# When the next head's first product may start: waiting for two of the sample updates in place of all of them

## The chip, the cores and the metric

One core of a Trainium2 chip runs the whole kernel. Its engines work side by side and are kept in step by semaphores: TensorE (PE; its weight loads are PEld), VectorE (DVE), ScalarE (ACT), GpSimd (POOL) and SyncE (SP), which issues most of the transfers. TensorE writes its products into eight banks of PSUM, numbered 0 to 7. The metric is the device time of one execution, the median of several runs, in microseconds (us).

## The reference, cut to what matters

The kernel computes one step of a decoder layer for 512 prompt tokens and 8 sample sequences of 4 tokens each: normalisation, one input projection, two token mixers side by side, merge, output projection, and a mixture of 32 experts. The change lies in the second mixer, gated linear attention with 4 heads. For each head it runs this over chunks of 32 tokens (over the 4 tokens of a sequence for the samples):

```python
def step(s, inp):
    q_c, k_c, v_c, a_c = inp
    cum = jnp.cumsum(a_c, axis=1)
    q_t = q_c * jnp.exp(cum)
    k_t = k_c * jnp.exp(-cum)
    inter = jnp.einsum('bthk,bhkv->bthv', q_t, s)
    att = jnp.where(causal, jnp.einsum('bthk,bshk->bhts', q_t, k_t), 0.0)
    intra = jnp.einsum('bhts,bshv->bthv', att, v_c)
    last = cum[:, -1]
    k_end = k_c * jnp.exp(last[:, None] - cum)
    s_new = s * jnp.exp(last)[..., None] + jnp.einsum('bshk,bshv->bhkv', k_end, v_c)
    return s_new, inter + intra
```

The line for `s_new`, taken for the 8 sample sequences, is the *sample update* of which this document speaks: a small product on TensorE and a multiply-add on VectorE. After the last head comes `o_g = rms_norm(o_g, o_norm_g) * silu(og_g)`; the product that makes `og_g` is the *output gate*.

## The kernel before, in words

Every engine has a program of its own, written out by hand, and it runs in that order; an instruction that waits holds all that stand behind it on its engine. The heads run one after the other (`for h in range(GH)`, h = 0 to 3, `GH` = 4), and then the output gate in four rounds `u`.

**A head on TensorE.** First comes the query product, `product(3, ...)`: 16 products of 128 x 272, 32 rows in the trace, into banks 6 and 7 (`product(w, ...)` writes the banks 2w and 2w + 1). Then `turned(h - 1, 4)` turns the last normalised tile of the head before, into bank 3. Then the key product, `product(2, ...)`, goes into banks 4 and 5. Values, decayed keys and four tiles of 128 tokens (`for i in range(PT)`) follow. In tile 2 stands the first round of sample updates, `sample_updates(0)`, behind tile 3 the second, `sample_updates(1)`, each with four small products, for j in `SAMPLE_ORDER` = (2, 3, 0, 1), product j into bank 4 + j. They end the head.

**The same on VectorE.** `samples_advanced(r)` (line 1560) takes the four products of a round out of their banks in the same order, and each adds 1 to the semaphore `state_s_new`. So this counts 8 to a head (`DEC_B` = 8), and at a head's end the last four are those of round 1. Behind them VectorE works on the last tile of outputs: `variance(4)` (line 1529), a power on POOL (line 743), `finish(4)` (line 1537), which adds to `on_ready`. Then it begins the next head's gate (line 1495 on) and scales the queries (line 1511) and the keys (lines 1513 and 1515) by it as soon as their products are done.

**The waits in question.** Before the query product of heads 1 to 3 TensorE waits until `state_s_new` is 8h, so until all updates of the head before are out of their banks. Behind the last head it waits until it is 32. The gate's first product (4 products, 8 rows in the trace) goes into bank 4, and its second, in front of which the last tile's turn stands, into bank 5.

**What comes behind.** The output gate, the merge gates and the two branches run on TensorE until about 723 us, then the output projection, the router and the experts. SyncE issues the expert weights as buffers come free; the last of the first nine loads wait for the router's products and the gathered rows.

Of the kernel before, what the change touches and what calls it, by code (L numbers as in the profile page):

```python
# [16 lines left out]
SEQ, DEC_B, DEC_T = 512, 8, 4  # L17
# [14 lines left out]
GH, GDK, GDV = 4, 128, 256  # L32
# [78 lines left out]
def layer_kernel(nc, x_prompt, x_sample, c_prompt, c_sample, cache_k, cache_v, state_gla, page_table,  # L111
# [4 lines left out]
    with ExitStack() as ctx:  # L116
# [3 lines left out]
        def sem(name):  # L120
            return ctx.enter_context(nc.semaphore(name))
# [56 lines left out]
        def s(name):  # L178
            if name not in S:
                S[name] = sem(name)  # L180
            return S[name]
# [70 lines left out]
        def landed(pe, n):  # L252
            pe.wait_ge(slot_sem[SLOT_ORDER[n]], stream[n][0])
            if isinstance(stream[n][1], tuple):
                paged = [m for m in PAGED.values() if SLOT_ORDER[m] == SLOT_ORDER[n] and m <= n]
                pe.wait_ge(page_sem[SLOT_ORDER[n]], 16 * PAGES // 4 * len(paged))
# [115 lines left out]


        TURNS = [0, PT, 1, 2, 3]
        SAMPLE_ORDER = (2, 3, 0, 1)
        place_of = {i: n for n, i in enumerate(TURNS)}

        mergedT, m_a, m_b = carve(2176 + KD * NT, KD * NT, 2 * NT, 2 * NT)
# [52 lines left out]
        class GatePairing:  # L431


            k, h, banks, low, high = KD, H4, (4, 5, 6), slice(0, H4), slice(H4, KD)
# [125 lines left out]
        def _(sp):  # L560
            sp.dma_start(x_tok[0:NS, PT, :], x_sample.rearrange("b t d -> (b t) d")).then_inc(s("x_in"), 16)
            sp.dma_start(x_tok[:, 0:PT, :], x_prompt[0].rearrange("(i p) d -> p i d", p=P)).then_inc(s("x_in"), 16)
            for n, (_, pieces, _) in enumerate(stream):
                if previous(n) is not None:
                    sp.wait_ge(*stream[previous(n)][2])
                if SLOT_ORDER[n] == EXTRA:
                    sp.wait_ge(s("hat_tr"), KD)
                if n == AFTER_SPARE:
                    sp.wait_ge(s("p_pv"), 2 * PAIRS * PT // 2)
                    sp.wait_ge(s("pv_s"), 2 * PAGES // 2)  # L570
                if isinstance(pieces, tuple):
                    sp.wait_ge(s("small_tables_in"), 16)
                    load_pages(sp, n, pieces, range(0, 8, 2), slot_sem)
                else:
                    for dst, src in pieces:
                        sp.dma_start(dst, src).then_inc(slot_sem[SLOT_ORDER[n]], 16)
# [261 lines left out]
        def _(act):  # L838
# [16 lines left out]
            for i, (_, T) in enumerate(TILES):  # L855
                last = act.activation(sq_junk[i][0:T, :], x_tok[0:T, i, :], ACT.Square, accum_out=var1[0:T, i:i + 1])
# [368 lines left out]
        def _(dve):  # L1225
# [190 lines left out]
            for z in range(UNITS + 4):  # L1416
# [10 lines left out]
                if z < UNITS:  # L1427
                    p, i = z // PT, z % PT
                    c = 32 + 8 * (z % 2)
                    n = P * (i + 1)  # L1430
# [12 lines left out]
                if 1 <= z <= UNITS:  # L1443
                    y = z - 1
                    c = 34 + 8 * (y % 2)
                    n = P * (y % PT + 1)
# [46 lines left out]
            for h in range(GH):  # L1493
# [60 lines left out]
                    dve.scalar_tensor_tensor(new, old, decay[:, c:c + 1], ps[:, 4 + c % 4, 0:GDV], ALU.mult, ALU.add)                       .then_inc(s("state_new"), 1)  # L1554

                def samples_advanced(r):
                    for n, j in enumerate(SAMPLE_ORDER):
                        b = 4 * r + j
                        dve.wait_ge(s("us_ps"), DEC_B * h + 4 * r + n + 1)
                        dve.scalar_tensor_tensor(state_s[:, b, :], state_s[:, b, :], decay[:, NCH + b:NCH + b + 1],  # L1560
                                                 ps[:, 4 + b % 4, 0:GDV], ALU.mult, ALU.add).then_inc(s("state_s_new"), 1)
# [3 lines left out]
                for i in range(PT):  # L1565
                    before = {1: 0, 2: 2, 3: 3}.get(i)
                    if before is not None:
                        variance(before)
                    dve.wait_ge(s("att_ps"), PT * h + i + 1)
                    masked(i, P, const("chunk_causal"), P * (i % 2))  # L1570
                    if i == 1:
                        masked(PT, NS, const("seq_causal"), 2 * P)
                    dve.wait_ge(s("u_ps"), PT * h + i + 1)
                    advanced(CPT * i)
                    if before is not None:
                        finish(before)
                    for c in range(CPT * i + 1, CPT * i + CPT):
                        advanced(c)
                    if i == 1:
                        dve.wait_ge(s("kend_ready"), h + 1)  # L1580
                        dve.tensor_tensor(kend_m, bc(kend[:, 4, :].unsqueeze(1), [P, 2, P]),
                                          bc(const("seq_pick").unsqueeze(2), [P, 2, P]), ALU.mult).then_inc(s("kend_m"), 1)
                        variance(1)
                        finish(1)
                    if i >= 2:
                        if i == 3 and h == GH - 1:
                            weights_mixed(OUT_GATE, 0)
                        samples_advanced(i - 2)
# [350 lines left out]
        def _(pe):  # L1939
            def mm(out, lhsT, rhs, start, stop, **k):  # L1940
                return pe.matmul(out, lhsT, rhs, start=start, stop=stop, **k)  # L1941

            def product(w, lhs, rhs, K, rows=P):

                for half in range(2):
                    for k in range(K):
                        last = mm(ps[0:rows, 2 * w + half, 0:HALF], lhs(k), rhs(k)[:, HALF * half:HALF * half + HALF], k == 0, k == K - 1)
                return last

            def turn(out, v):  # L1950
                n = v.shape[0]
                return pe.transpose(out, v, ident[0:n, 0:n])  # L1952
# [244 lines left out]
            for z in range(1, UNITS + 3):  # L2197
# [17 lines left out]
                if z >= 3:  # L2215
# [9 lines left out]
                    for j in range(i + 1):  # L2225
                        for o in range(2):
                            h = 2 * p + o
# [46 lines left out]
            def turned(h, n):  # L2274

                pe.wait_ge(s("on_ready"), 5 * h + n + 1)
                if 5 * h + n:
                    pe.wait_ge(s("og_T"), 5 * h + n)
                for a in range(2):
                    last = turn(ps[:, 3, P * a:P * a + P], on_[:, P * a:P * a + P])  # L2280
                last.then_inc(s("on_tr"), 1)
# [3 lines left out]
            for h in range(GH):  # L2285
# [3 lines left out]
                wk = grid(w[:, KD * P:2 * KD * P], KD)  # L2289
                wv = grid(w[:, 2 * KD * P:], KD)  # L2290
                if h:
                    pe.wait_ge(s("state_s_new"), DEC_B * h)
                product(3, lambda k: wq[:, k, :], lambda k: hT[:, k, :], KD).then_inc(s("qk_ps"), 1)
                if h:
                    turned(h - 1, 4)
                product(2, lambda k: wk[:, k, :], lambda k: hT[:, k, :], KD).then_inc(s("qk_ps"), 1)
                if h:
                    pe.wait_ge(s("og_T"), 5 * h)
# [5 lines left out]
                pe.wait_ge(s("qkt_ready"), h + 1)  # L2304
                def sample_updates(r):
                    pe.wait_ge(s("state_new"), NCH * h + CPT * (r + 2) + CPT)
                    for j in SAMPLE_ORDER:
                        rows = slice(NS * j, NS * j + NS)
                        mm(ps[:, 4 + j, 0:GDV], kend_m[rows, r, :], v_g[rows, 4, :], True, True).then_inc(s("us_ps"), 1)

# [16 lines left out]
                for i in range(PT):  # L2327
                    t0, n = P * i, place_of[i]
# [57 lines left out]
                           skip_group_check=True).then_inc(s("inter"), 1)  # L2386
                sample_updates(1)

            pe.wait_ge(s("state_s_new"), DEC_B * GH)

            first, last = token_half

# [7 lines left out]
            def operands(b, u, whole, mix):  # L2400

                w0, w1 = b.block(2 * u), b.block(2 * u + 1)
                return ((w0[:, b.low, :], lambda k: whole[:, k, first]), (b.mix(u), lambda k: mix(1, k)),
                        (w0[:, b.high, :], lambda k: whole[:, b.h + k, first]), (w0[:, b.low, :], lambda k: mix(2, k)),
                        (w1[:, b.low, :], lambda k: mix(0, k)), (w0[:, b.high, :], lambda k: whole[:, b.h + k, last]),
                        (w1[:, b.high, :], lambda k: mix(3, k)))

            def step_product(b, u, j, ops):

                if j == 1:  # L2410
                    pe.wait_ge(*b.step("mixed", u, 2))
                elif j == 2:
                    pe.wait_ge(*b.step("kept", u, 1))
                elif j == 3:
                    pe.wait_ge(*b.step("mixed", u, 3))
                    pe.wait_ge(*b.step("sums", u, 1))
                elif j == 5:
                    pe.wait_ge(*b.step("mixed", u, 4))
                    pe.wait_ge(*b.step("sums", u, 2))
                elif j == 6:  # L2420
                    pe.wait_ge(*b.step("sums", u, 3))
                half_product(b, j, *ops[j])

            every_token = lambda m, k: hT_mix[:, m, k, :]
            for u in range(GH):
                landed(pe, OG[u])
                ops = operands(OUT_GATE, u, hT, every_token)
                for j in range(7):
                    if u and j == 0:
                        pe.wait_ge(*OUT_GATE.step("sig", u - 1, 1))  # L2430
                    elif u and j == 1:
                        pe.wait_ge(*OUT_GATE.step("sums", u - 1, 4))
                    elif u and j == 4:
                        pe.wait_ge(*OUT_GATE.step("sums", u - 1, 5))
                    elif j == 1:
                        turned(GH - 1, 4)
                        pe.wait_ge(s("hT_mixed"), 4)
                    step_product(OUT_GATE, u, j, ops)
# [287 lines left out]
```

## Time and profile before

| what | us |
|---|---|
| three timed runs, median | 1300.35 |
| three timed runs, lowest to highest | 1300.03 to 1301.06 |
| the profiled execution, device time | 1299.43 |
| its span, first to last instruction | 1297.4 |
| TensorE busy in the span | 1165.5 |
| VectorE busy | 524.7 |
| ScalarE busy | 225.0 |
| GpSimd busy | 230.4 |

The profile is of one execution, and its times count from the first instruction. It has a page of totals and a trace that can be asked for any stretch. In a timeline a bracket behind a row is the idle time of that engine before it, with what ended it; a row without one followed the row before it closely. Matmul ends are modelled, so rows of TensorE can overlap by some tenths of a microsecond. A single product is two rows here. The mean granted clock of TensorE over the span is 0.979 of full speed, where 1.00 is 2.4 GHz.

### The profile page before, as it was taken

The page shows a single profiled execution, that of the slowest core. Times are in us where ns is not written, and L with a number is a line of the kernel's source. Part 1 is how long each engine was busy: PE and PEld are TensorE (multiplying, and loading weights), DVE is VectorE, ACT ScalarE, POOL GpSimd, SP SyncE. Part 2 cuts the span into 40 slices and gives each one's busy share as a digit, 9 for nine tenths or more (in the row PEclk, how much of TensorE's full clock was granted, in tenths as well). Part 3 has the DMA queues.
Part 4 walks back from the last instruction along what each step waited for, and adds up shares of the span by engine and source line. Part 5 has one row for each costly group of instructions (what it writes and reads, how often), then busy time and mean ns, then how long its engine had stood idle before and what let it go on. Part 6 is the DMA issues. An engine that isn't in the chain of part 4 may idle for free.

```text
span 1297.4 us, 20453 instructions
## 1 busy us (share of the span) xinstructions
PE 1165.5 (90%) x7849; PEld 735.6 (57%) x7849; DVE 524.7 (40%) x1094; ACT 225.0 (17%) x506; POOL 230.4 (18%) x279
## 2 busy tenths in 40 slices
PE   3999998999999989999999997999978788778796
PEld 2344443465667658888888455656544354444463
DVE  3398966524253554454454447221211111111112
ACT  4122225431222321201100222000000000000000
POOL 2432344200010411430000101111111101111001
PEclk9999999999999999999999996999999989999999
DMA  9997999998253434215433727999999999999994
GB/s 354 372 283 280 356 378 386 378 379 323 70 166 104 126 106 115 57 38 139 122 130 130 267 63 235 420 415 417 411 420 420 417 416 419 417 414 418 415 414 167
DMA packets 118392, 368.15 MB, mean 284 GB/s; under 512 B 12604, under 2 KB 58573, under 8 KB 98966
## 3 DMA queue, kind: packets, MB, share of 16 engines
q1 hardware_dynamic: 93408, 304.44, 60.5%
q0 software_dynamic: 21328, 55.24, 13.8%
q10 hardware_dynamic: 3558, 7.13, 1.8%
q8 instruction: 66, 1.08, 0.3%
q14 instruction: 32, 0.26, 0.1%
HBM read 354.61 MB, written 22.36 MB: 291 GB/s over the span
## 4 chain that ended last, share of the span: by engine, by line
PE 65%; DMA 23%; SPq 4%; DVE 3%; issue 2%; ACT 2%; DVEq 0%; ACTq 0%; POOLq 0%
PE ps L1941 62%; DMA hx<-in_w_exp_gate 10%; DMA ring<-in_w_exp_gate 6%; DMA ring<-in_w_exp_up 4%; PE ps L1952 3%; SPq L583 2%; SPq L588 1%; DMA ring<-in_cache_v 1%; DMA work<-in_x_prompt 1%; DMA ring<-in_cache_k 1%; DMA h_rows<-ring 1%; DVE work L1560 0%; SPq L554 0%; DVE work L1896 0%; SPq L556 0%
## 5 line engine op out<-in xcount | busy, mean ns | idle before, releaser
L1941 PE MATMUL ps<-ring,work 128*64 128x256 f32 (+4 forms) x2064 | 295.5, 438 | 42.0 <-DMA ring<-in_w_exp_up 16.6
L1941 PEld LDWEIGHTS ps<-ring,work 128*64 128x64 f32 (+2 forms) x2064 | 157.9, 139 | 161.6 <-issue 84.0
L1941 PE MATMUL ps<-hx,ring 128*128 128x272 f32 x928 | 218.2, 397 | 7.6 <-DVE work L1560 7.6
L1941 PE MATMUL ps<-ring,hx 128*32 128x256 f32 (+3 forms) x1232 | 209.3, 458 | 7.1 <-ACT hx L879 3.6
L1941 PEld LDWEIGHTS ps<-hx,ring 128*128 128x128 f32 x928 | 177.7, 192 | 45.8 <-issue 6.6
L1941 PEld LDWEIGHTS ps<-ring,hx 128*32 128x32 f32 (+1 forms) x1232 | 108.1, 139 | 94.3 <-issue 75.7
L1941 PE MATMUL ps<-work 128*32 128x256 f32 (+12 forms) x1186 | 134.0, 398 | 21.0 <-DVE work L1255 10.0
L1941 PE MATMUL ps<-hx,work 128*64 128x256 f32 (+2 forms) x784 | 114.3, 412 | 22.0 <-DMA hx<-in_w_exp_up 9.2
L1894 DVE TENSOR_TENSOR work<-work,ps 128x256 f32<-128x256 f32 x32 | 13.5, 421 | 251.1 <-ACT work L1200 251.1
L800 POOL DMA_INDIRECT out<-work x32 | 50.5, 1578 | 328.5 <-DVE work L1906 328.5
L1941 PEld LDWEIGHTS ps<-hx,work 128*64 128x64 f32 (+2 forms) x784 | 69.5, 144 | 66.9 <-issue 29.5
L1941 PEld LDWEIGHTS ps<-work 128*32 128x32 f32 (+6 forms) x1186 | 59.2, 144 | 76.6 <-issue 58.8
L1200 ACT ACTIVATE work<-ps 128x256 f32<-128x256 f32 x32 | 12.3, 383 | 415.1 <-PE ps L1941 415.1
L1952 PE MATMUL ps<-cst,work 128*128 128x128 f32 (+4 forms) x349 | 58.6, 296 | 15.2 <-DMA hx<-in_shape_table 5.0
L1316 DVE STREAM_TRANSPOSE ring<-ring 128x4096 f32<-128x4096 f32 x15 | 66.3, 4433 | 6.7 <-DMA ring<-in_cache_k 6.6
L1906 DVE SCALAR_TENSOR_TENSOR work<-ps,work 128x512 f32<-128x512 f32 x32 | 24.0, 751 | 107.3 <-PE ps L1941 107.3
L1952 PEld LDWEIGHTS ps<-cst,work 128*128 128x128 f32 (+4 forms) x349 | 46.0, 182 | 37.4 <-issue 20.0
L1941 PE MATMUL ps<-work,ring 128*128 128x272 f32 (+2 forms) x296 | 61.1, 356 | 0.7 <-ACT ring L1156 0.7
L1941 PEld LDWEIGHTS ps<-work,ring 128*128 128x128 f32 (+1 forms) x296 | 49.5, 186 | 12.1 <-issue 2.7
L1482 DVE TENSOR_TENSOR work<-ps,work 128x272 f32<-128x272 f32 x60 | 26.3, 439 | 55.3 <-PE ps L1941 55.2
L1941 PE MATMUL ps<-ring 128*32 128x512 f32 (+1 forms) x248 | 46.4, 515 | 0.0
L556 POOL DMA_DIRECT2D ring<-in_cache_v x64 | 35.3, 552 | 48.7 <-issue 45.4
(333 smaller groups left out, 932.4 us busy)
## 6 DMA issues: line engine op xcount, KB each, us to landing
ring<-in_w_exp_gate SPq DMA_DIRECT2D x21, 2048.0 KB, 40.8
ring<-in_w_exp_down SPq DMA_DIRECT2D x42, 1024.0 KB, 39.2
ring<-in_w_exp_up SPq DMA_DIRECT2D x21, 2048.0 KB, 40.7
ring<-in_w_ada SPq DMA_DIRECT2D x12, 2048.0 KB, 17.4
hx<-in_w_exp_gate SPq DMA_DIRECT2D x11, 2048.0 KB, 41.1
hx<-in_w_exp_up SPq DMA_DIRECT2D x10, 2048.0 KB, 39.3
work<-in_w_exp_down SPq DMA_DIRECT2D x20, 1024.0 KB, 39.3
ring<-in_cache_v SPq DMA_DIRECT2D x64, 256.0 KB, 9.7
```

Of the source, the lines that this page charges most:

```text
L556: eng.dma_start(slot(n)[:, AW * q:AW * q + AW], src).then_inc(sems[SLOT_ORDER[n]], 16)
L583: sp.dma_start(weights_at(p, m), src).then_inc(weights_sem(p, m)[0], 16)
L588: sp.dma_start(grid(down_at(p), 2)[:, h, :], src[:, h, :]).then_inc(landing, 16)
L800: pool.indirect_dma_start(y_rows, bass.IndirectOffsetOnAxis(ap=index, axis=0), ye[r], None, bounds_check=2 * SEQ - 1, oob_is_err=False, co ...
L1200: act.activation(hid[par], ps[:, 2 + par, 0:256], ACT.Silu).then_inc(s("hid_gate"), 1)
L1316: dve.transpose(slot(n), slot(n)).then_inc(s("page_tr"), 1)
L1482: dve.tensor_tensor(dst, ps[:, b.banks[bank], 0:HALF], other, ALU.add).then_inc(b.sem("sums"), 1)
L1894: dve.tensor_tensor(hid[par], hid[par], ps[:, 2 + par, 256:512], ALU.mult).then_inc(s("hid"), 1)
L1906: dve.scalar_tensor_tensor(ye[r], ps[:, 4 + par, :], weight, g2h, ALU.mult, ALU.mult).then_inc(s("ye_ready"), 1)
L1941: return pe.matmul(out, lhsT, rhs, start=start, stop=stop, **k)
L1952: return pe.transpose(out, v, ident[0:n, 0:n])
```

## The change

Three waits on `state_s_new` are changed and two are added. Before the query product of heads 1 to 3 TensorE now waits until it is 8h − 2: the two updates of the last round whose products lie in banks 6 and 7, which the query product writes. The wait for 8h stands in front of the key product, behind the turn. Behind the last head the wait is for 29 in place of 32, one update of the last round. The wait for 32 stands in front of the last tile's turn, ahead of the gate's second product. In the last head alone, the order of the updates in both rounds becomes 0, 1, 2, 3, on TensorE and on VectorE, so that the first one is that of bank 4.

```diff
-        SAMPLE_ORDER = (2, 3, 0, 1)
+        SAMPLE_ORDER = [(2, 3, 0, 1)] * (GH - 1) + [(0, 1, 2, 3)]
...
                 def samples_advanced(r):
-                    for n, j in enumerate(SAMPLE_ORDER):
+                    for n, j in enumerate(SAMPLE_ORDER[h]):
...
                 if h:
-                    pe.wait_ge(s("state_s_new"), DEC_B * h)
+                    pe.wait_ge(s("state_s_new"), DEC_B * h - 2)
                 product(3, lambda k: wq[:, k, :], lambda k: hT[:, k, :], KD).then_inc(s("qk_ps"), 1)
                 if h:
                     turned(h - 1, 4)
+                    pe.wait_ge(s("state_s_new"), DEC_B * h)
                 product(2, lambda k: wk[:, k, :], lambda k: hT[:, k, :], KD).then_inc(s("qk_ps"), 1)
...
                 def sample_updates(r):
                     pe.wait_ge(s("state_new"), NCH * h + CPT * (r + 2) + CPT)
-                    for j in SAMPLE_ORDER:
+                    for j in SAMPLE_ORDER[h]:
...
-            pe.wait_ge(s("state_s_new"), DEC_B * GH)
+            pe.wait_ge(s("state_s_new"), DEC_B * GH - 3)
...
                     elif j == 1:
+                        pe.wait_ge(s("state_s_new"), DEC_B * GH)
                         turned(GH - 1, 4)
                         pe.wait_ge(s("hT_mixed"), 4)
```

No instruction is added or taken away on any engine, and apart from the order of the last head's updates none changes its place. On TensorE, at the start of head 1, the rows L1952 are the turn and the x16 behind it is the key product:

```order
 L1952 MATMUL ps<-cst,work 128x128 [waits og_T,on_ready]
 L1952 MATMUL ps<-cst,work 128x128
-L1941 MATMUL ps<-hx,ring 128x272 x16
+L1941 MATMUL ps<-hx,ring 128x272 [waits state_s_new]
+L1941 MATMUL ps<-hx,ring 128x272 x15
 L1941 MATMUL ps<-ring,hx 32x256 [waits og_T]
 L1941 MATMUL ps<-ring,hx 32x256 x7
```

Only the wait for all eight updates has come in, at the key product's first row; heads 2 and 3 read the same. On TensorE behind the last head, the first two rows are the gate's first product, L1952 is the last tile's turn, and the row behind it begins the gate's second product:

```order
 L1941 MATMUL ps<-hx,ring 128x272 [waits slot1_landed,state_s_new]
 L1941 MATMUL ps<-hx,ring 128x272 x3
-L1952 MATMUL ps<-cst,work 128x128 [waits og_T,on_ready]
+L1952 MATMUL ps<-cst,work 128x128 [waits og_T,on_ready,state_s_new]
 L1952 MATMUL ps<-cst,work 128x128
 L1941 MATMUL ps<-hx,ring 128x272 [waits gate_mixed,hT_mixed]
```

Here the turn has taken up the wait for all 32 updates, beside the two that it had; the first product's wait names the same semaphore as before, with the lower number.

## Rows read from the trace of the kernel before

**Rows 1.** The page: span, and busy us (share) xinstructions of each engine.

```profile
span 1297.4 us, 20453 instructions
PE 1165.5 (90%) x7849; PEld 735.6 (57%) x7849; DVE 524.7 (40%) x1094; ACT 225.0 (17%) x506; POOL 230.4 (18%) x279
```

**Rows 2.** Timeline of TensorE: start us, us, engine line op, out<-in, xcount [idle before<-releaser].

```profile
267.04 1.16 PE L1941 MATMUL ps<-work,gk 128*128 128x272 f32 x4 [1.01 <-ACT work L1016]
...
324.01 7.57 PE L1941 MATMUL ps<-hx,ring 128*128 128x272 f32 x32 [1.82 <-DVE work L1560]
331.42 0.38 PE L1952 MATMUL ps<-cst,work 128*128 128x128 f32 x2
...
380.56 9.26 PE L1941 MATMUL ps<-hx,ring 128*128 128x272 f32 x32 [1.82 <-DVE work L1560]
...
430.86 7.57 PE L1941 MATMUL ps<-hx,ring 128*128 128x272 f32 x32 [1.82 <-DVE work L1560]
...
475.13 0.44 PE L1952 MATMUL ps<-cst,work 128*128 128x128 f32 x2 [0.99 <-DVE work L1537]
...
479.44 2.99 PE L1941 MATMUL ps<-hx,ring 128*128 128x272 f32 x8 [2.15 <-DVE work L1560]
```

**Rows 3.** Chain of waits, behind the gate's first product: start us, us, what.

```profile
482.85 240.55 PE ps L1941 x1062
```

**Rows 4.** Windows: busy by engine, granted clock, DMA share, GB/s; towards the expert stage.

```profile
780.00:800.00 20.00, 16.26 (x121) 12.30 (x120) 14.23 (x64) 6.87 (x12) 1.55 (x2) 0.78 0.85 279
...
820.00:840.00 20.00, 19.02 (x144) 11.99 (x146) 6.73 (x17) 1.14 (x3) 4.68 (x3) 1.00 1.01 417
```

**Rows 5.** Timeline of TensorE in the expert stage, its first wait for weights.

```profile
939.73 3.67 PE L1941 MATMUL ps<-hx,work 128*64 128x256 f32 x32 [0.71 <-DMA hx<-in_w_exp_gate]
```

**Rows 6.** Timeline of SyncE's queue, 800 to 820 us: expert loads it issues.

```profile
807.01 0.80 SPq L588 DMA_DIRECT2D ring<-in_w_exp_down  x2
807.86 1.17 SPq L588 DMA_DIRECT2D work<-in_w_exp_down  x2
```

**Rows 7.** Timeline of VectorE: first and last update of head 1's second round.

```profile
378.76 0.48 DVE L1560 SCALAR_TENSOR_TENSOR work<-work,stats,ps 128x256 f32<-128x256 f32 x1 [0.82 <-PE ps L1941]
...
379.94 0.47 DVE L1560 SCALAR_TENSOR_TENSOR work<-work,stats,ps 128x256 f32<-128x256 f32 x1
```

**Rows 8.** Timeline of VectorE in head 1: queries scaled, then keys.

```profile
335.06 0.72 DVE L1511 SCALAR_TENSOR_TENSOR work<-ps,work 128x544 f32<-128x544 f32 x1
339.18 0.72 DVE L1513 TENSOR_TENSOR work<-ps,work 128x544 f32<-128x544 f32 x1 [3.39 <-PE ps L1941]
```

**Rows 9.** Timeline of VectorE and POOL behind the last head.

```profile
477.74 1.65 DVE L1560 SCALAR_TENSOR_TENSOR work<-work,stats,ps 128x256 f32<-128x256 f32 x4
479.30 0.14 DVE L1529 TENSOR_SCALAR stats<-stats 128x1 f32<-128x1 f32 x1
...
479.53 0.55 POOL L743 TENSOR_TENSOR stats<-stats,cst 128x1 f32<-128x1 f32 x1 [5.25 <-DVE stats L1529]
...
480.11 0.48 DVE L1537 SCALAR_TENSOR_TENSOR work<-ps,stats,ong 128x256 f32<-128x256 f32 x1 [0.66 <-POOL stats L743]
```

**Rows 10.** Windows behind six stops of TensorE; the clock is third from the end.

```profile
267.00:269.00 2.00, 1.96 (x9) 1.68 (x10) 1.33 (x5) 0.00 (x0) 0.91 (x1) 1.00 1.02 426
324.00:326.00 2.00, 1.99 (x9) 1.69 (x10) 1.11 (x2) 0.26 (x1) 1.99 (x3) 1.00 0.17 61
381.50:385.00 3.50, 3.50 (x9) 2.63 (x9) 0.75 (x2) 2.65 (x4) 1.06 (x2) 0.51 1.09 350
430.50:432.50 2.00, 1.64 (x7) 1.43 (x8) 1.34 (x4) 0.00 (x0) 1.64 (x3) 1.00 0.08 20
475.00:477.00 2.00, 1.87 (x20) 1.02 (x20) 1.93 (x5) 0.67 (x3) 0.00 (x0) 1.00 1.21 290
480.50:484.00 3.50, 3.50 (x11) 2.62 (x10) 0.79 (x2) 0.67 (x2) 1.03 (x2) 0.51 0.64 225
```

## Prediction

> **What bounds the kernel now.** I read the page first: TensorE is busy for 90% of the span [rows 1]. That share is a mean over stages, so the second view is TensorE's timeline at the four places that the change touches: the start of heads 1, 2 and 3 and of the output gate [rows 2]. What to see there is the bracket, the idle time before a row. TensorE stands idle for 1.82 us before each of the three query products (324.01, 380.56, 430.86) and 2.15 us before the gate's first product (479.44), and all four brackets name VectorE's line 1560, the sample updates. Between these places the rows follow each other with almost no bracket, so a start that comes earlier moves all that follows. The chain of waits says how far: from 482.85 it stays on TensorE for 240.55 us without a break [rows 3].
>
> The last part has another bound. Its transfers run at 417 GB/s [rows 4], and from 939.73 on TensorE waits for expert weights (first bracket 0.71 us) [rows 5]. Whether an earlier gain lives through that stage depends on when its stream of transfers begins. Between 780 and 800 us the rate is only 279 GB/s [rows 4]. The queue is full from the loads that SyncE issues at 807.01 and 807.86 on [rows 6], and by the code these wait for gathered rows and router products, which stand at the end of TensorE's chain. So the stream begins earlier by what the chain gains, and the end with it. I carry the whole gain through.
>
> **The change part by part.**
>
> *Query product of heads 1 to 3.* Nothing is removed; the wait asks for six updates of eight instead of eight. The four updates of a round begin 0.393 us apart: (379.94 − 378.76) / 3 [rows 7]. The last of them ends at 379.94 + 0.47 = 380.41 and the product begins at 380.56, so the lag from VectorE to TensorE is 0.15 us. Two updates fewer are 2 × 0.393 = 0.79 us per head, and 3 × 0.79 = 2.36 us in all. The idle before the product falls from 1.82 to 1.03 us. Of the weights that the product also waits for nothing shows: the bracket is 1.82 us three times over, as it would not be if a transfer came last [rows 2].
>
> *Key product.* It now carries the wait for the two updates left. They end 0.79 us after the query product has begun, and that product takes 7.57 us [rows 2], which covers the wait; without that cover it would cost the 0.79 us that was gained. A satisfied wait costs nothing that shows: the turn at 331.42 carries two and has no bracket [rows 2]. Its cost lies between 0 and the 0.15 us of lag that a wait showed when it really held, and I take 0.
>
> *What else hangs on a head's start.* VectorE's gate chain doesn't move with TensorE, because it follows the updates. It has scaled the query by 335.06 + 0.72 = 335.78 and then stands idle for 3.39 us until the key product is done [rows 8]. With TensorE 0.79 us earlier this slack is 2.6 us, so nothing new is late there. The cost is 0.
>
> *Output gate, the start.* In the last head the order of the four updates becomes 0, 1, 2, 3, so that bank 4 is free after the first of the last round. The number and shape of the updates stay. The gate's first product waits for that one update: 3 × 0.393 = 1.18 us earlier, at 478.26 instead of 479.44.
>
> *Output gate, a new stop.* The turn of the last tile, which stands behind the first product, needs VectorE's normalised rows. These come from the updates' end by way of POOL (479.53) and VectorE's line 1537 (480.11 + 0.48 = 480.59), and none of it moves [rows 9]. At full clock the first product (8 rows of a head's 32) hands on after (331.42 − 324.01) / 4 = 1.85 us, that is at 478.26 + 1.85 = 480.11. So TensorE will stop again for about 0.54 us, until some 480.65. This is the wait that comes late next. Its bounds are 0 (the product still runs at half clock and covers it) and 0.99 us, the bracket at 475.13, which is the same wait one tile before [rows 2]. The wait for all 32 updates, added at this place, ends at 479.4 and is hidden by it.
>
> *The clock.* Twice TensorE's granted clock fell to the lower of its levels, 1.2 of 2.4 GHz, right behind one of these brackets: the windows 381.50 to 385.00 and 480.50 to 484.00 show 0.51 [rows 10]. The first followed a stop of 1.82 us and the second a stop of 2.15 us. The other two stops of 1.82 us left it at the upper level, 1.00, and so did the stops of 1.01 us (267.04) and 0.99 us (475.13) [rows 2, 10]. The price is in the rows: the query product took 9.26 us in head 2 against 7.57 us in head 1, so 1.69 us; by the windows it is 3.50 × 0.49 = 1.71 us for either fall. After the change the stops are 1.03 us in the heads and 0.97 + 0.54 us in the gate. These are nearer to the stops of 1 us, which never cost the clock here, than to those of 1.8 us, of which one in three did. So I take both falls as gone: 1.69 + 1.71 us. The bounds are 0 and that sum.
>
> The Trainium skill ("TensorE: Matmul & The Clock Gate", section "Why this matters for your kernels") warns only of stops longer than any of these four. By that rule none of the four would have cost the clock, and the sum would be the shorter waits alone, 3.54 us less the new stop. The trace differs: two of the four did, 0.51 in both windows, and the measurement decides; I leave the rule a chance below as a rival, in the form that the falls don't depend on these stops.
>
> *Sum.* 2.36 (heads) + 1.69 (clock in head 2) + 1.18 − 0.54 + 1.71 (gate) = 6.40 us. The profiled execution took 1299.43 us, 2.03 us more than its span, so it would come to 1293.0 us. The median of the three runs lies 0.92 us higher, at 1300.35, so the forecast for the median is 1293.95, rounded to 1294.0 us. Timed runs may have other numbers of falls than the profiled one; one fall more or less is 1.7 us, so this case reaches from 1292.3 to 1295.7 us.
>
> **The rivals.**
>
> *The clock falls all the same.* If the falls come from something other than the length of these stops, both stay, and the first product of the gate at half clock covers the new stop. What is left is 2.36 + 1.18 = 3.54 us: 1296.8 us. With one of them it is about 1295.2 us. For it: two equal stops of 1.82 us gave 1.00 and only the third 0.51, so the length doesn't decide alone. Against it: four short stops, no fall.
>
> *The gain is swallowed, or the wait isn't the last.* If the expert stage's transfers began by something that doesn't move with TensorE, or if the query product were held by its weights as soon as the updates let it go, the time stays at 1300.3 us. For it: the last 350 us are bound by transfers. Against it: the rate of 279 GB/s before the two loads at 807, and the brackets of equal length in all three heads.
>
> *Slower.* The place is the same four starts and the gate's new second stop, the mechanism the clock: TensorE resumes earlier but in five places after a stop, and if the clock fell behind each of them the price would be 5 × 1.7 = 8.5 us, where the profiled run pays 3.4. The loss of 5.1 us would outweigh the 3.54 − 0.54 = 3.0 us gained, and the time would be 1302.4 us. It decides from the fourth fall on; up to three the change stays ahead. Against it: each stop is shorter than the one in its place, and short ones never fell.
>
> **How the numbers follow.** The forecast has a chance of 0.62, the rival on the clock 0.22, the swallowed gain 0.12, the slower case 0.04. A measurement of this kernel can tell about 0.2%, or 2.6 us, from no change, so faster means below 1297.75 us. Both the forecast and the rival on the clock lie below: 0.84. The swallowed gain is "same", 0.12, and slower has 0.04. For the range I take the forecast's own lower end, 1292.3 us, and go up past the clock's rival at 1296.8 to 1297.2 us; the two cases above that hold 0.16.
>
> **What would show it.** In the trace after, the brackets before the three query products should read about 1.03 us and still name line 1560, and the one before the gate's first product about 0.97 us. The turn in front of the gate's second product should have a new bracket of about half a microsecond naming line 1537. The granted clock should be 1.00 in the first microseconds behind all four starts, and the query product of each head should take 7.5 us. The two loads that SyncE now issues at 807.01 should come some 6.4 us earlier, and the span should shrink by as much. If they come earlier and the end does not, the transfers took the gain. If the brackets are still 1.8 us, the wait was another. If a window behind a start shows 0.5, the clock's rival is right.

## The result and the profile after

The changed kernel takes 1294.45 us (median of 6 runs, 1293.18 to 1296.15), the kernel before beside it 1300.44 us. The ratio is 0.995, with a 95% interval of 0.9939 to 0.9962: 5.99 us less by the medians, where 6.4 were forecast. (The ratio is not the quotient of the two medians, here and below; by it the gain is 6.5 us, by its interval 4.9 to 7.9.) The profiled execution after took 1294.05 us with a span of 1292.1 us, 5.3 us less than the span before.

The timeline of TensorE after, at the places of [rows 2] (start us, us, engine line op, out<-in, xcount, and in brackets the idle time before the row):

```profile
324.30 7.57 PE L1941 MATMUL ps<-hx,ring 128*128 128x272 f32 x32 [1.04 <-DVE work L1560]
331.71 0.38 PE L1952 MATMUL ps<-cst,work 128*128 128x128 f32 x2
331.93 7.50 PE L1941 MATMUL ps<-hx,ring 128*128 128x272 f32 x32
...
380.05 7.57 PE L1941 MATMUL ps<-hx,ring 128*128 128x272 f32 x32 [1.04 <-DVE work L1560]
...
427.88 7.57 PE L1941 MATMUL ps<-hx,ring 128*128 128x272 f32 x32 [1.04 <-DVE work L1560]
...
475.29 2.10 PE L1941 MATMUL ps<-hx,ring 128*128 128x272 f32 x8 [0.97 <-DVE work L1560]
477.72 0.41 PE L1952 MATMUL ps<-cst,work 128*128 128x128 f32 x2 [0.33 <-issue]
```

The brackets before the three query products read 1.04 instead of 1.82 us, the one before the gate 0.97 instead of 2.15. Head 2's query product takes 7.57 instead of 9.26 us. The key product at 331.93 has no bracket, so the wait that was added there held nothing up. The turn at 477.72 has a bracket that its row before did not have: the new second stop.

The windows behind those starts (busy time by engine; the granted clock is third from the end) answer to [rows 10]:

```profile
324.30:326.30 2.00, 2.00 (x9) 1.69 (x10) 1.34 (x5) 0.00 (x0) 1.22 (x3) 1.00 0.41 130
380.00:382.00 2.00, 1.95 (x9) 1.66 (x10) 1.34 (x5) 0.00 (x0) 1.17 (x3) 1.00 1.09 346
382.00:384.00 2.00, 2.00 (x10) 1.67 (x9) 0.53 (x1) 1.39 (x3) 0.84 (x1) 1.00 1.09 349
428.00:430.00 2.00, 2.00 (x9) 1.67 (x10) 1.34 (x5) 0.00 (x0) 1.34 (x3) 1.00 0.21 49
475.30:477.30 2.00, 2.00 (x8) 1.42 (x8) 1.34 (x5) 0.00 (x0) 0.75 (x2) 1.00 0.33 78
478.00:480.00 2.00, 2.00 (x11) 1.68 (x10) 0.21 (x1) 1.17 (x3) 0.55 (x1) 1.00 0.64 205
```

The granted clock is 1.00, so 2.4 GHz, in all of them; both stretches at 1.2 GHz are gone. SyncE's first two loads of the expert stage, from its queue's timeline after (beside [rows 6]):

```profile
801.87 0.80 SPq L588 DMA_DIRECT2D ring<-in_w_exp_down  x2
802.72 1.27 SPq L588 DMA_DIRECT2D work<-in_w_exp_down  x2
```

They come 5.14 us earlier, and the span is 5.3 us shorter: the stage that waits for transfers let the gain through.

To see where the time went, the two traces are cut at the starts of the query products and of the gate, and at ScalarE's first row of the output stage (723.42 before, 718.11 after). That row of after, from ScalarE's timeline:

```profile
718.11 1.02 ACT L1165 ACTIVATE ring<-ps 128x1024 f32<-128x1024 f32 x1 [26.88 <-PE ps L1941]
```

The table holds the distances in us, each the difference of two start times, for these two kernels and for the experiments below:

| kernel | head 0 to 1 | head 1 to 2 | head 2 to 3 | head 3 to gate | gate to output stage | sum |
|---|---|---|---|---|---|---|
| before | 55.98 | 56.55 | 50.30 | 48.58 | 243.98 | 455.39 |
| changed | 55.19 | 55.75 | 47.83 | 47.41 | 242.82 | 449.00 |
| changed, again | 55.20 | 55.76 | 47.83 | 47.39 | 242.83 | 449.01 |
| heads only | 55.20 | 55.75 | 47.83 | 48.58 | 242.30 | 449.66 |
| gate only | 55.98 | 58.23 | 50.30 | 47.40 | 242.82 | 454.73 |
| stops filled | 57.14 | 56.48 | 48.55 | 48.60 | 242.30 | 453.07 |
| stops lengthened | 56.56 | 58.60 | 49.20 | 50.85 | 243.99 | 459.20 |
| taken further | 54.81 | 55.37 | 47.43 | 47.41 | 242.30 | 447.32 |

The change shortened this part by 455.39 − 449.00 = 6.39 us. The span gained 1.1 us less because head 0 began at 269.11 after, against 268.03 before, which is ahead of all that the change touches: TensorE there met a wait for cached values. Its row after:

```profile
243.61 3.62 PE L1941 MATMUL ps<-ring,hx 128*32 128x512 f32 x16 [2.35 <-DMA ring<-in_cache_v]
```

Before, the same 16 rows began without a bracket, and a smaller stop came one step later, with no fall behind it:

```profile
242.86 1.92 PE L1941 MATMUL ps<-ring,hx 128*32 128x512 f32 x16
...
248.76 1.92 PE L1941 MATMUL ps<-ring,hx 128*32 128x512 f32 x16 [1.29 <-DMA ring<-in_cache_v]
```

So this run had a stop and a fall of the clock outside the change. The kernel before had a fall outside it too, earlier: behind a stop of 2.71 us at 204.56 its granted clock was 0.57 between 204 and 208 us, where after shows 1.00 behind a stop of 2.70 us. The 1.1 us is what is left of the two.

### The profile page after: what moved, and what is told of

Same layout as the page of the kernel before. It is cut to its first block, busy times and chain, and to the rows that moved or that the text cites. A ratio compares the mean times of both kernels' runs of the same rounds, so it can differ in the third digit from the quotient of the medians.

```text
span 1292.1 us, 20453 instructions
## 1 busy us (share of the span) xinstructions
PE 1159.8 (90%) x7849; PEld 731.6 (57%) x7849; DVE 523.0 (40%) x1094; ACT 224.9 (17%) x506; POOL 230.0 (18%) x279
## 3 DMA queue, kind: packets, MB, share of 16 engines
q8 instruction: 66, 1.08, 0.3%
## 4 chain that ended last, share of the span: by engine, by line
PE 63%; DMA 24%; SPq 4%; DVE 4%; issue 3%; ACT 2%; ACTq 0%; DVEq 0%; POOLq 0%
PE ps L1941 60%; DMA hx<-in_w_exp_gate 10%; DMA ring<-in_w_exp_gate 6%; DMA ring<-in_w_exp_up 4%; PE ps L1952 3%; SPq L583 2%; DMA ring<-in_cache_v 1%; DMA ring<-in_cache_k 1%; SPq L588 1%; DMA work<-in_x_prompt 1%; DMA h_rows<-ring 1%; SPq L556 1%; DVE work L1896 0%; SPq L554 0%; DVE ring L1316 0%
## 5 line engine op out<-in xcount | busy, mean ns | idle before, releaser
L1941 PE MATMUL ps<-hx,ring 128*128 128x272 f32 x928 | 215.0, 393 | 4.1 <-DVE work L1560 4.1
L1952 PE MATMUL ps<-cst,work 128*128 128x128 f32 (+4 forms) x349 | 58.5, 298 | 15.3 <-DMA hx<-in_shape_table 5.3
L1952 PEld LDWEIGHTS ps<-cst,work 128*128 128x128 f32 (+4 forms) x349 | 46.2, 183 | 37.4 <-issue 19.5
```

## The experiments

The theory: a shorter stop gains its length; beyond that a stop of about 2 us often costs TensorE's clock, and one of about 1 us does not. The main rival: the falls of the clock have nothing to do with these stops. In a timed run the number of falls isn't seen, so the ratios serve for totals and the profiles for the cause.

**The heads alone.** The changed kernel with the gate as before:

```diff
-        SAMPLE_ORDER = [(2, 3, 0, 1)] * (GH - 1) + [(0, 1, 2, 3)]
+        SAMPLE_ORDER = [(2, 3, 0, 1)] * GH
-            pe.wait_ge(s("state_s_new"), DEC_B * GH - 3)
+            pe.wait_ge(s("state_s_new"), DEC_B * GH)
-                        pe.wait_ge(s("state_s_new"), DEC_B * GH)
                         turned(GH - 1, 4)
```

> The change at the three heads alone: the query products wait for six updates of eight, the output gate waits for all as before and the last head's order is the old one. Theory (a shorter stop gains its length, and a long stop also costs the clock): brackets of 1.04 us before the three query products, 2.15 us before the gate; the clock falls behind the gate's stop alone. Gain 3 x 0.79 + 1.69 = 4.0 us, so about 1296.4 us beside 1300.4 us. Rival (the falls of the clock have nothing to do with these stops): a query product of 9.26 us is seen again and the gain is 2.4 us, 1298.1 us.

Measured: 1294.6 us, ratio 0.9955 (0.9936 to 0.9975) to 1299.7 us before. The timeline of TensorE at head 2 and at the gate:

```profile
378.37 7.57 PE L1941 MATMUL ps<-hx,ring 128*128 128x272 f32 x32 [1.04 <-DVE work L1560]
...
474.78 2.10 PE L1941 MATMUL ps<-hx,ring 128*128 128x272 f32 x8 [2.14 <-DVE work L1560]
476.71 0.38 PE L1952 MATMUL ps<-cst,work 128*128 128x128 f32 x2
```

The heads did as expected: each start 0.79 us earlier and no fall. The gate did not: its stop of 2.14 us was followed by no fall here (its 8 rows took 2.10, not 2.99 us), so the profile gained 455.39 − 449.66 = 5.73 us where 4.0 were expected. By time the gain is 5.1 us by the medians, and the interval, 3.2 to 8.3 us, leaves out the rival's 2.4. A stop of this length can cost the clock and need not. It also prices the fall: the same gate, with the same stop, takes 242.30 us to the output stage without the fall and 243.98 with it, so 1.68 us.

**The gate alone.** The changed kernel with the heads as before:

```diff
-                    pe.wait_ge(s("state_s_new"), DEC_B * h - 2)
+                    pe.wait_ge(s("state_s_new"), DEC_B * h)
                 product(3, lambda k: wq[:, k, :], lambda k: hT[:, k, :], KD).then_inc(s("qk_ps"), 1)
                 if h:
                     turned(h - 1, 4)
-                    pe.wait_ge(s("state_s_new"), DEC_B * h)
```

> The change at the output gate alone: the last head's order of updates and the wait for the first of them, with the three query products waiting for all eight as before. Theory: brackets of 1.82 us three times, 0.97 us before the gate and then a second stop of 0.3 to 0.5 us; no fall of the clock behind the gate; the heads keep their one fall or so in three. Gain 1.18 - 0.54 + 1.71 = 2.35 us, about 1298.1 us. Rival (falls independent): the clock still falls behind the gate's first product, gain 1.2 us, 1299.2 us.

Measured: 1298.67 us, ratio 0.9986 (0.997 to 1.0002), which can't be told from no change by time and fits both expectations. The timeline of TensorE:

```profile
324.11 9.26 PE L1941 MATMUL ps<-hx,ring 128*128 128x272 f32 x32 [1.82 <-DVE work L1560]
...
382.34 9.26 PE L1941 MATMUL ps<-hx,ring 128*128 128x272 f32 x32 [1.82 <-DVE work L1560]
...
432.64 7.57 PE L1941 MATMUL ps<-hx,ring 128*128 128x272 f32 x32 [1.82 <-DVE work L1560]
...
480.04 2.10 PE L1941 MATMUL ps<-hx,ring 128*128 128x272 f32 x8 [0.97 <-DVE work L1560]
482.47 0.41 PE L1952 MATMUL ps<-cst,work 128*128 128x128 f32 x2 [0.33 <-issue]
```

Two of the three stops of 1.82 us cost the clock, a query product of 9.26 us each, one more than in the profile of the kernel before. The gate lost none, and its two columns of the table gain 1.18 + 1.16 = 2.34 us, as expected; the additional fall in the heads takes 1.68 of it back.

**The stops filled.** The kernel before, its four waits untouched, with TensorE at work in the stops:

```diff
+            def fill(h, n):
+                pe.wait_ge(s("og_T"), 5 * h + 4)
+                for _ in range(n):
+                    mm(ps[:, 3, 0:HALF], ident, hT[:, 0, 0:HALF], True, True)
...
                 if h:
+                    fill(h - 1, 3)
                     pe.wait_ge(s("state_s_new"), DEC_B * h)
...
+            fill(GH - 1, 4)
             pe.wait_ge(s("state_s_new"), DEC_B * GH)
```

> The kernel before with its four waits unchanged, but TensorE works through the stops: three products of 128 x 272 on constants, into the free bank 3, before each query product's wait, and four before the gate's. They take 1.39 and 1.85 us, less than the stops of 1.82 and 2.15 us, and their results are not used. No wait gets shorter, so only the clock can gain. Theory: brackets of 0.3 to 0.5 us, granted clock 1.00 behind all four, query products of 7.5 us each, the product starts no earlier against VectorE's updates; gain of the two falls, 3.4 us, about 1297.0 us. Rival (falls independent of the stops): as before, 1300.4 us, and windows of 0.5 behind one or two starts.

Measured: 1296.45 us, ratio 0.9965 (0.9952 to 0.9977): 3.25 us less by the medians, 3.0 to 6.2 by the interval, with no wait made shorter; the rival's time, that of the kernel before, lies outside. The timeline of TensorE at head 1 (the first row is the filling) and at head 0:

```profile
322.82 1.64 PE L1941 MATMUL ps<-hx,cst 128*128 128x272 f32 x6
324.62 7.60 PE L1941 MATMUL ps<-hx,ring 128*128 128x272 f32 x32 [0.16 <-DVE work L1560]
```

```profile
266.06 1.63 PE L1941 MATMUL ps<-work,gk 128*128 128x272 f32 x4 [1.01 <-ACT work L1016]
267.48 16.09 PE L1941 MATMUL ps<-hx,ring 128*128 128x272 f32 x64
```

The three query products took 7.60 us each and the gate's 8 rows 2.10. The brackets shrank to 0.15 or 0.16 us and to nothing at the gate, less than the 0.3 to 0.5 expected. A query product now began 0.05 to 0.06 us behind the last update's end, where it was 0.15 before; at the gate it is 0.05 in both. From head 1's product to the output stage it is 395.93 us against 399.41 before, 3.48 us less, where the two falls were priced at 3.40 and about 0.1 us is those sooner starts. This tells the clock's part from the waits' part: it goes away when TensorE works through the stops. In this profile a fall stands elsewhere, at head 0: behind a stop of 1.01 us the query and key products took 16.09 us together instead of 14.83. So a stop of 1 us is not safe in itself.

**The stops lengthened.** The kernel before, with one more VectorE operation in each last round:

```diff
                         b = 4 * r + j
+                        if r == 1 and n == 1:
+                            dve.tensor_reduce(wts[:, 0, h:h + 1], hT[:, 0, 0:SEQ], AX.X, ALU.max)
```

> The kernel before with longer stops: at each head's end VectorE does one reduction over 512 columns (about 0.7 us, its result is not used) between the first and the second update of the last round. Theory: brackets of 2.5 us before the query products and 2.85 us before the gate; each costs its 0.7 us and now each also costs the clock, so 4 x 0.7 + 2 further falls x 1.7 = 6.2 us more, about 1306.6 us. Rival (falls independent): one or two falls as before, 4 x 0.7 = 2.8 us more, about 1303.2 us. If the expert stage swallowed what is won or lost here, the time would stay at 1300.4 us in either case.

Measured: 1304.86 us, ratio 1.0036 (1.0018 to 1.0054), 5.2 us slower by the medians, 2.3 to 7.0 by the interval, which holds both expectations; only the profile tells them apart. The timeline of TensorE (lines two further down):

```profile
327.11 9.04 PE L1943 MATMUL ps<-hx,ring 128*128 128x272 f32 x32 [2.41 <-DVE work L1562]
...
385.71 7.57 PE L1943 MATMUL ps<-hx,ring 128*128 128x272 f32 x32 [2.41 <-DVE work L1562]
...
434.91 9.26 PE L1943 MATMUL ps<-hx,ring 128*128 128x272 f32 x32 [2.41 <-DVE work L1562]
...
485.76 2.73 PE L1943 MATMUL ps<-hx,ring 128*128 128x272 f32 x8 [2.74 <-DVE work L1562]
```

The stops grew by 0.59 us, not 0.7. Three of four cost the clock (9.04, 9.26, 2.73 us), not all four. The table's sum is 3.81 us more than before: 4 × 0.59 = 2.36 for the stops and 1.45 for one further fall, so three falls where the theory had four and the rival one or two. The first load of the expert stage came at 813.63 and the span ended 490.3 us later; before it is 490.4, after the change 490.2. A loss ahead of the expert stage comes out at the end as a gain does.

**The changed kernel taken further.** The query product's halves wait apart (`second` is a wait between the halves in `product`), and the turn steps behind the gate's second product:

```diff
-                    pe.wait_ge(s("state_s_new"), DEC_B * h - 2)
-                product(3, lambda k: wq[:, k, :], lambda k: hT[:, k, :], KD).then_inc(s("qk_ps"), 1)
+                    pe.wait_ge(s("state_s_new"), DEC_B * h - 3)
+                product(3, lambda k: wq[:, k, :], lambda k: hT[:, k, :], KD, second=(s("state_s_new"), DEC_B * h - 2) if h else None).then_inc(s("qk_ps"), 1)
...
                     elif j == 1:
-                        pe.wait_ge(s("state_s_new"), DEC_B * GH)
-                        turned(GH - 1, 4)
+                        pe.wait_ge(s("state_s_new"), DEC_B * GH - 2)
                         pe.wait_ge(s("hT_mixed"), 4)
+                    elif not u and j == 2:
+                        pe.wait_ge(s("state_s_new"), DEC_B * GH)
+                        turned(GH - 1, 4)
```

On ScalarE the copy of the gate's first product also moves ahead of that of the turned tile, since the third product waits for it.

> The changed kernel taken further. The query product's first half (bank 6) waits for five updates of eight and its second half (bank 7) for six; at the gate the last tile's turn goes behind the second product, whose wait is for 30, and ScalarE takes the first product's result before the turned tile. Theory: brackets of 0.65 us before the three query products, 0.97 us before the gate, no second stop at the gate, no fall of the clock. Gain beside the changed kernel 3 x 0.39 + 0.33 = 1.5 us, about 1292.9 us where the changed kernel reads 1294.4; beside the kernel before some 7.5 us. Rival (the next thing in line is late at once): a head's start is then held by another wait, the brackets name something else, and the time stays with the changed kernel's.

Measured: 1292.25 us, ratio 0.9934 (0.9919 to 0.9948). The timeline of TensorE at head 1 and at the gate:

```profile
323.23 7.57 PE L1942 MATMUL ps<-hx,ring 128*128 128x272 f32 x32 [0.65 <-DVE work L1561]
...
473.44 3.93 PE L1942 MATMUL ps<-hx,ring 128*128 128x272 f32 x16 [0.97 <-DVE work L1561]
477.21 0.38 PE L1955 MATMUL ps<-cst,work 128*128 128x128 f32 x2
477.43 6.81 PE L1942 MATMUL ps<-hx,ring 128*128 128x272 f32 x29
```

The brackets are 0.65 us, the second stop at the gate is gone, and the part of the table is 1.68 us shorter than in the changed kernel (1.5 expected). No other wait took the updates' place, so the rival has fallen. It was the fastest kernel of the study. The changed kernel beside it took 1295.75 us, and this difference of the medians, 3.5 us, is more than the traces explain.

**The changed kernel again**, unedited, beside the one above.

> The changed kernel as it is, beside the further one and the kernel before on the same chip. Theory: about 6 us below the kernel before, brackets of 1.04 us three times, 0.97 and 0.33 us at the gate, granted clock 1.00 behind all of them, so no fall at stops of about 1 us in a second profile either. Rival (falls independent of the stops): one or two windows of 0.5 behind a head's start or the gate's, as the kernel before had.

Measured: 1295.75 us, ratio 0.9963 (0.9948 to 0.9977) to 1300.58 us before: 4.83 us less by the medians, where about 6 were expected, and the interval reaches 6.8. The profile repeated the first one to 0.02 us in every column of the table, with brackets of 1.04, 1.04, 1.04, 0.97 and 0.33 us. Its timeline at head 2 and at the gate:

```profile
379.78 7.57 PE L1941 MATMUL ps<-hx,ring 128*128 128x272 f32 x32 [1.04 <-DVE work L1560]
...
475.00 2.10 PE L1941 MATMUL ps<-hx,ring 128*128 128x272 f32 x8 [0.97 <-DVE work L1560]
477.44 0.41 PE L1952 MATMUL ps<-cst,work 128*128 128x128 f32 x2 [0.33 <-issue]
```

Again no row is slow behind a start. Over all eight profiles, the four starts were reached 12 times after a stop of 1.8 us or more, and the clock fell 7 times (kernel before 2 of 4, gate only 2 of 3, heads only 0 of 1, lengthened 3 of 4). They were reached 20 times after a stop of 1.04 us or less, and it fell not once. Ahead of head 0, where all these kernels are the same, the profiles agree: at about 204 us the clock fell behind 4 of 8 stops of 2.7 us, and between 240 and 250 us behind 4 of 4 waits for cached values of 1.96 to 2.35 us and behind none of 4 of 1.08 to 1.30 us. The rival by which the falls don't depend on the stops has fallen. What decides whether a stop of about 2 us costs the clock stays open.

## Why the prediction was right

- **Heads.** 0.79 us for each start was forecast, and the distances that hold nothing else (head 0 to 1, head 1 to 2) shrank by 0.79 and 0.80 us. The wait added in front of the key product cost nothing, as the lack of a bracket at 331.93 shows.
- **What hangs on a head's start.** The cost of 0 was right, and the reason half wrong: VectorE's gate chain does move with TensorE in head 1. ScalarE copies the turned tile (line 1039), and that waits for the turn behind the query product; only then come its exponentials, which VectorE's scaling waits for. ScalarE's copy before, then after, and VectorE's scaling of queries and keys after, beside [rows 8]:

```profile
331.84 0.38 ACT L1039 ACTIVATE work<-ps 128x256 f32<-128x256 f32 x1 [2.82 <-PE ps L1952]
...
332.13 0.38 ACT L1039 ACTIVATE work<-ps 128x256 f32<-128x256 f32 x1 [2.04 <-PE ps L1952]
...
335.35 0.72 DVE L1511 SCALAR_TENSOR_TENSOR work<-ps,work 128x544 f32<-128x544 f32 x1
...
339.47 0.72 DVE L1513 TENSOR_TENSOR work<-ps,work 128x544 f32<-128x544 f32 x1 [3.39 <-PE ps L1941]
```

  The queries are scaled 11.05 us behind the query product's start in both kernels, and the slack before the keys stayed at 3.39 us, where 2.6 was worked out (3.40 in head 2); the 0.78 us came off ScalarE's idle time. In head 3 the slack did shrink, from 3.10 to 2.33 us.
- **Clock in head 2.** 1.69 us forecast; head 2 to 3 shrank by 2.47 us = 0.79 + 1.68.
- **Gate, start.** 1.18 us forecast, 1.17 measured (48.58 to 47.41).
- **Gate, clock and second stop.** 1.71 − 0.54 = 1.17 us forecast, 1.16 measured (243.98 to 242.82). The parts too: the fall is 1.68 us (heads only), and the stop costs 242.82 − 242.30 = 0.52 us. What was wrong is how it would look: the bracket reads 0.33 us and names "issue", not line 1537, because the 8 rows before it are shown with 2.10 us and not 1.85. The start of the turn was right: 2.43 us behind the product's start where 2.39 were worked out. That the normalised rows (line 1537) hold the turn is read from the three things that it waits for. After, the updates end at 474.76 + 1.65 = 476.41, the ScalarE copy that adds to `og_T` ends at 472.62 + 0.38 = 473.00, and line 1537 ends at 477.13 + 0.48 = 477.61, 0.11 us before the turn:

```profile
472.62 0.38 ACT L1074 ACTIVATE work<-ps 128x256 f32<-128x256 f32 x1 [2.14 <-PE ps L1952]
...
474.76 1.65 DVE L1560 SCALAR_TENSOR_TENSOR work<-work,stats,ps 128x256 f32<-128x256 f32 x4
...
477.13 0.48 DVE L1537 SCALAR_TENSOR_TENSOR work<-ps,stats,ong 128x256 f32<-128x256 f32 x1 [0.66 <-POOL stats L743]
```

  The stop went away when the turn was moved behind the next product.
- **Sum.** 6.40 us forecast, 6.39 in the table. By the medians it is 5.99 us, and 4.83 in the repeat. The profile's span gained 5.3, and the expert loads came 5.14 us earlier, not 6.4; the rest was lost ahead of head 0, as shown above.
- **The expert stage.** From the first load at 801.87 to the end it is 490.2 us, before 490.4: the gain came through whole.
- **The reason given for the clock** was too simple. "Short ones never fell" held at the places of the change, but one stop of 1.01 us at head 0 did cost the clock in another kernel. And "one in three" for 1.8 us rested on three rows; with more profiles it is 3 of 6, and with the gate's stops of 2.15 us 4 of 8. That the profile of the kernel before had just two falls, and that profile was what the forecast was worked out from, was a draw. Two of four is what those eight stops give on the mean; a profile with none or with four falls would have put the forecast off by 3.4 us. So 6.40 against 6.39 compares two readings of the same draw, and that the timed medians came out near it is in part luck. The shorter waits, 3.54 us less 0.52 for the new stop, hang on no draw.

## What to carry to other kernels

Where an engine waits for a whole round of results before it writes a shared memory again, ask which of them lie where it writes first: the wait for those alone, with the rest placed in front of the next step, gains the difference as long as that step covers it. Order the round so that these come first. On TensorE a stop costs more than its length when the clock falls behind it, so price a stop by its bracket and by the rows behind it, and count falls over several profiles, since one profile shows only one draw.

## What the runs showed of the hardware that was not expected

Stops of the same length at the same place cost TensorE's clock in one run and not in another: the gate's stop of 2.15 us did before, and 2.14 us with the heads alone did not. A fall cost 1.68 to 1.69 us at these products, and 1.47 us once (9.04 against 7.57 us). It could be avoided with no wait made shorter, by products whose results nobody uses: 3.48 us less between head 1 and the output stage.
